# The gMLP mix in eight groups behind eight items, and the last q of each head rotated ahead of a weight split

## The chip, the cores and the metric

The kernel runs on 8 cores of one Trainium2 chip, one program for all cores and no exchange between them. The metric is device time in microseconds (us) of the slowest core, as the median of several runs. The profile shows one execution, on its slowest core, which here is core 5 of cores 0 to 7. TensorE's clock has two levels, 1.2 and 2.4 GHz; the profile gives the granted clock as a share of full speed, so 0.50 is 1.2 GHz and 1.00 is 2.4 GHz.

## The reference, cut to what matters

```python
# one layer, for 512 prompt rows and 8 x 8 sample rows that use the same weights
q, k, v, z_b, u, v_a, z_a, g_a, g_b = split(x @ w_in + b_in)     # x (rows, 2048), w_in (2048, 17408)
q, k = rope(q, pos), rope(k, pos)                                # 3 dilation groups x 8 heads x 128
o_b = merge over 3 groups of softmax(q k' / sqrt(128) + mask) v  # weights from the log-sum-exp
# branch A, the gMLP: chunks of 128 rows, 8 channel groups of 128
u, va = gelu(u), layer_norm(gelu(v_a), ln_v_g, ln_v_b)
mixed[c, i, g, :] = sum_j tril(w_s)[g, i, j] * va[c, j, g, :] + b_s[g, i]
y_a = u * mixed * silu(z_a)
y_b = o_b * silu(z_b)
merged = sigmoid(g_a) * (y_a @ w_o_a) + sigmoid(g_b) * (y_b @ w_o_b)
y = layer_norm(alpha * x + merged @ w_out, ln_g, ln_b)
```

All data is float32. The kernel keeps that precision on TensorE by splitting each weight tile and each activation into a rounded upper part and a short lower part.

## The kernel before, in words

Each core owns 72 rows (64 prompt rows and 8 sample rows) of the result, and it reads all the weights. The weights come as 168 items of 1 MB, in the order of the list ITEMS; each item is loaded in two halves of 512 KB. An item's number is n. The first 144 items are eight frames of 18 items, one frame for each head f (FRAME = 18): first k, q and v of the head's three dilation groups, and between and behind them blocks for the gates and the gMLP. In every frame the last q is at place 6 (group 0), a v at places 7 and 9, and one other item at place 8. The last 24 items are the output projections.

A half goes through three engines before TensorE reads it:

- SyncE issues the load into one of 6 half slots of `ring` (L400). It waits until VectorE has split the half that was in the slot.
- ScalarE copies the half with rounding into `wh` (L685). It waits for the load, and for TensorE to have read the half that was six halves earlier in `wh`.
- VectorE subtracts, `wl = ring - wh` (L385, in `split_half`). This also frees the slot in `ring`.

TensorE multiplies item n (L491, L493, L496 for items whose weights stand still in the array, L527 to L529 for the long items whose weights stream). ScalarE and VectorE work on the step of item n together with the halves of item n + 3 (LEAD = 3). All four engines run one program in the order of the items; there is no planner, the order on each engine is that in which the loops write the instructions, and the numbers at the top of the file (POS_..., AT_...) say behind which item something stands.

VectorE's step of a q or k item n was: add the upper and lower sums of item n (`add_upper`, L861), split the first half of item n + 3, rotate q or k by position (`turn_by_position`, L884 to L892), split the second half. TensorE computes a head's scores (`scores`, L613 to L618) behind the item at place 8, and waits there for the six rotations of the head. VectorE then masks the scores (L906) and ScalarE takes the exponentials (L770).

The gMLP mix is 8 groups of 3 float32 matmuls, 72 columns wide (L590). Each is recorded as two passes, so the mix has 48 records. The groups go to two PSUM banks, 4 and 3, four groups each. Both quarters stood behind item 79, which is place 7 of frame 4 (AT_MIX = 79), as one block. VectorE adds the bias and multiplies into `ya` (`gate_mixed`, L958 and L961), also in the step of item 79. GpSimd has multiplied `ya` by `za` before that (L475), and when `ya` is done it issues the load of the second set of gate biases (L478), 72 rows of 2048 floats, which is 590 kB. Head 4's scores write bank 3, so they wait until `gate_mixed` has read it.

Of the kernel before, what the change touches and what calls it, by code (L numbers as in the profile page):

```python
# [14 lines left out]
P = 128  # L15
# [127 lines left out]
def last_of_sum(n):  # L143

    kind, _, _, i = ITEMS[n]
    return i == {"gate": QUAD - 1, "oa": 1, "ob": 1}.get(kind, i)
# [31 lines left out]
AT_STATS = (item_no("va", 0, 3) + 2, FRAME * (LAST_VA + 1) - 1)  # L178
AT_SQRT = AT_STATS[1]
AT_NORM = (AT_SQRT, AT_SQRT + 4, AT_SQRT + 4)  # L180
AT_MIX = FRAME * MIX_FRAME + 7
AT_YA = AT_MIX + 6
AT_YB = FRAME * (HEADS - 1) + POS_PV + 1


# [18 lines left out]
TURNS = []  # L204
for _n in range(N_ALL):
    if (_f := head_at(_n, POS_VTURN)) is not None:
        TURNS += [(_n, "v", (_f, 0)), (_n, "v", (_f, 1))]
    if (_f := head_at(_n, POS_PTURN)) is not None:
        TURNS += [(_n, "p", (_f, 0)), (_n, "p", (_f, 1))]
    if _n > 0 and ITEMS[_n - 1][0] == "va":  # L210
        TURNS += [(_n, "va", ITEMS[_n - 1][2])]
    if _n == AT_MIX:
        TURNS += [(_n, "mix", 0), (_n, "mix", 1)]
    if ITEMS[_n - 1][0] == "ob" and last_of_sum(_n - 1):
        TURNS += [(_n, "m", ITEMS[_n - 1][2])]
P_TILES = (NEW_TILES, CACHE_TILES)
# [19 lines left out]
def build(nc, x_t, x_rows, w_items, bias_t, bias_gates, cache_k, cache_v, w_st, bs_rows, ln_v_g, ln_v_b, ln_g, ln_b,  # L236
# [3 lines left out]
    with ExitStack() as ctx:  # L240
# [240 lines left out]
        def _(pe):  # L481
# [59 lines left out]
            def turn_bank(i):  # L541
                if TURN_USE[i]:

                    pe.wait_ge(turn_read[bank_no(*TURNS[i][1:])], TURN_USE[i])
                return bank_of(i)

            def turn_task(i):
# [31 lines left out]
                        last = pe.transpose(bank[0:rows, t * P:(t + 1) * P], vaT[:, which % 2, t * P:t * P + rows],  # L579
                                            ident[:])  # L580
                if what == "mix":

                    pe.wait_ge(v_norm, VA_TILES)
                    pe.wait_ge(wst_masked, 1)
                    bank = turn_bank(i)
                    for g in range(4 * which, 4 * which + 4):
                        col = (g - 4 * which) * ROWS
                        for t in range(VA_TILES):
                            rows = min(P, VA_N - t * P)
                            last = mm(bank[:, col:col + ROWS], vN[0:rows, t, g * P:(g + 1) * P], wst[0:rows, t, g],  # L590
                                      start=t == 0, stop=t == VA_TILES - 1)
                if what == "m":

                    pe.wait_ge(merge_done, which + 1)
# [1 line left out]
                    for t in range(QUAD):  # L596
                        last = pe.transpose(bank[:, t * ROWS:(t + 1) * ROWS], merged[0:ROWS, which, t * P:(t + 1) * P],
                                            ident[0:ROWS, 0:ROWS])
                last.then_inc(turned, 1)

            def scores(f):

# [51 lines left out]
            for n in range(N_ALL):  # L654
                kind = ITEMS[n][0]
                {"gate": gate, "oa": branch, "ob": branch, "out": output}.get(kind, project)(n)
                while task < len(TURNS) and TURNS[task][0] == n:
                    turn_task(task)
                    task += 1
                if (f := head_at(n, POS_SCORE)) is not None:  # L660
                    scores(f)
                if (f := head_at(n, POS_PV)) is not None:
                    weigh_values(f)
# [158 lines left out]
        def _(dve):  # L822
# [178 lines left out]
            for n in range(-LEAD, N_ALL):  # L1001
                kind = ITEMS[n][0] if n >= 0 else None
                if (f := head_at(n, POS_NORM)) is not None:
                    invert_sums(f)
                if (f := head_at(n, POS_PV + 1)) is not None:
                    gate_head(f)
                if n + LEAD == 0:
                    split_x(0)

                if kind in ("oa", "ob") and last_of_sum(n):  # L1010
                    merge(n)
                for i, (m, what, _) in enumerate(TURNS):
                    if m == n and what == "m":
                        split_merged(i)
                if n in NARROW:
                    add_upper(n)
                if kind == "gate" and last_of_sum(n):
                    add_gate(n)
                for half in range(2):
                    if (m := ahead(n)) is not None:  # L1020
                        split_half(m, half)
                    if half == 0 and n == AT_YB:
                        split_y(1)
                    if n + LEAD == 0:
                        for part in X_AFTER[half]:
                            split_x(part)
                    if half == 0 and kind in ("q", "k"):
                        turn_by_position(n)
                if n < 0:
                    continue  # L1030
                if n in AT_STATS:
                    v_statistics(AT_STATS.index(n))
                for t in range(VA_TILES):
                    if n == AT_NORM[t]:
                        v_normalise(t)
                if n == AT_MIX:
                    gate_mixed(turn_no("mix", 0))
                    gate_mixed(turn_no("mix", 1))
                if (f := head_at(n, POS_SCORE)) is not None:
                    mask_scores(f)  # L1040
                if n == AT_YA:
                    split_y(0)
                if n >= N_ALL - QUADS:
                    residual(n)
# [138 lines left out]
```

## Time and profile before

| what | value |
|---|---|
| median of 3 runs | 734.42 us (731.73 to 735.86) |
| span of the profiled execution, slowest core | 729.1 us (cores from 716.0 to 729.1) |
| the median less that span | 5.3 us |
| TensorE matmul busy | 666.3 us, 91% |
| TensorE weight load busy | 541.9 us, 74% |
| VectorE busy | 541.8 us, 74% |
| ScalarE busy | 463.8 us, 64% |
| bytes moved | 196.50 MB, mean 270 GB/s |
| chain that ended last | PE 58%, DMA 17%, DVE 11%, ACT 5%, issue 5%, SP queue 3% |

The page gives the profiled execution by its span, from the first to the last instruction; the timed runs have 5.3 us more around it. In the profile PE is TensorE, DVE is VectorE, ACT is ScalarE, POOL is GpSimd and SP is SyncE. An arrow with a name behind an idle time says what the engine was waiting for. The chain that ended last is followed back from the last instruction. TensorE carries most of it, and loads of the weights most of the rest.

### The profile page before, as it was taken

The numbers are of one execution on the slowest core, as the hardware profiler recorded it, in microseconds if no ns is written. First come the engines' busy times: TensorE is split into PE (matmuls) and PEld (weight loads), VectorE is DVE, ScalarE is ACT, GpSimd is POOL, SyncE is SP. The second block draws the span as 40 slices with busy tenths as digits, with TensorE's granted clock in tenths as the row PEclk, the third lists the DMA queues.
The fourth block names the chain that finished last, engine by engine and source line by source line (L and its number), as shares of the span: only waits on it lengthen the run. The fifth ranks groups of instructions, "written<-read, shape, count | busy, mean of one in ns | idle before, by whom it ended". The sixth has DMA issues, their size and how long they took to land.

```text
span 729.1 us, 12664 instructions; the slowest of 8 cores (716.0 to 729.1 us)
## 1 busy us (share of the span) xinstructions
PE 666.3 (91%) x5024; PEld 541.9 (74%) x5024; DVE 541.8 (74%) x773; ACT 463.8 (64%) x584; POOL 13.8 (2%) x19
## 2 busy tenths in 40 slices
PE   3796999899999999979999999999999994988893
PEld 2595998789999999768986689669867972645451
DVE  3686767776688679787784778978887864788888
ACT  5653875478465965486643855886577544876762
POOL 0000012000000000000000000000000000000000
PEclk9987999989999999979998999999999997999997
DMA  8999999999679896999695999998999899999991
GB/s 254 290 244 268 248 302 288 269 297 282 199 230 308 227 307 179 302 261 311 208 336 173 242 323 268 318 292 268 309 294 300 259 253 253 296 296 322 302 341 58
DMA packets 63710, 196.50 MB, mean 270 GB/s; under 512 B 12996, under 2 KB 16452, under 8 KB 63508
## 3 DMA queue, kind: packets, MB, share of 16 engines
q1 hardware_dynamic: 62580, 191.13, 86.6%
q0 software_dynamic: 1072, 4.57, 2.2%
q8 instruction: 40, 0.66, 0.3%
q14 instruction: 18, 0.15, 0.1%
HBM read 193.28 MB, written 2.39 MB: 268 GB/s over the span
## 4 chain that ended last, share of the span: by engine, by line
PE 58%; DMA 17%; DVE 11%; ACT 5%; issue 5%; SPq 3%; DVEq 0%; ACTq 0%
PE acc L491 21%; DMA ring<-in_w_items 17%; PE acc L496 11%; PE acc L493 6%; DVE wl L385 5%; ACT wh L685 4%; PE acc L527 3%; PE acc L528 3%; PE acc L529 3%; PE score L630 3%; PE score L590 1%; SPq L400 1%; DVE rot L884 1%; PE score L618 1%; PE score L613 1%
## 5 line engine op out<-in xcount | busy, mean ns | idle before, releaser
L385 DVE TENSOR_TENSOR wl<-ring,wh 128x1024 bf16<-128x1024 f32 x336 | 404.0, 1222 | 139.0 <-ACT wh L685 136.5
L685 ACT ACTIVATE wh<-ring 128x1024 fp32r<-128x1024 f32 x336 | 346.2, 1053 | 154.6 <-DMA ring<-in_w_items 129.3
L491 PE MATMUL acc<-xhl,wh 128*128 128x144 f32 (+3 forms) x1664 | 319.2, 304 | 22.2 <-DVE wl L385 16.3
L491 PEld LDWEIGHTS acc<-xhl,wh 128*128 128x128 f32 x1664 | 239.3, 193 | 34.5 <-DVE wl L385 14.9
L496 PE MATMUL acc<-xb,wl 128*128 128x72 bf16 (+3 forms) x1664 | 149.2, 234 | 0.0
L493 PE MATMUL acc<-xhl,wh 128*128 128x392 f32 (+1 forms) x384 | 122.2, 330 | 0.0
L496 PEld LDWEIGHTS acc<-xb,wl 128*128 128x128 bf16 x1664 | 94.0, 99 | 24.6 <-issue 5.9
L527 PE MATMUL acc<-wh,xhl 128*72 128x512 f32 x128 | 74.8, 585 | 9.7 <-DVE wl L385 9.7
L493 PEld LDWEIGHTS acc<-xhl,wh 128*128 128x128 f32 x384 | 74.5, 194 | 0.1
L528 PE MATMUL acc<-wh,xhl 128*72 128x512 f32 x128 | 52.1, 407 | 0.0
L529 PE MATMUL acc<-wl,xb 128*72 128x512 bf16 x128 | 50.2, 392 | 0.0
L527 PE MATMUL score<-wh,xhl 128*72 128x512 f32 x64 | 37.6, 588 | 0.4 <-DVE wl L385 0.3
L527 PEld LDWEIGHTS acc<-wh,xhl 128*72 128x72 f32 x128 | 19.1, 150 | 24.4 <-DVE wl L385 10.5
L707 ACT ACTIVATE st<-acc,bias 128x72 f32<-128x72 f32 (+1 forms) x40 | 13.6, 341 | 24.4 <-PE acc L496 22.4
L884 DVE TENSOR_TENSOR rot<-st,sin 64x72 f32<-64x72 f32 (+2 forms) x48 | 18.3, 382 | 13.3 <-ACT st L704 12.0
L528 PE MATMUL score<-wh,xhl 128*72 128x512 f32 x64 | 25.7, 402 | 0.0
L528 PEld LDWEIGHTS acc<-wh,xhl 128*72 128x72 f32 x128 | 19.3, 150 | 8.5 <-issue 1.3
L529 PE MATMUL score<-wl,xb 128*72 128x512 bf16 x64 | 24.7, 386 | 0.0
L529 PE MATMUL acc<-wl,y 128*72 128x512 bf16 x64 | 24.2, 378 | 0.0
L529 PEld LDWEIGHTS acc<-wl,xb 128*72 128x72 bf16 x128 | 14.7, 115 | 12.4 <-issue 1.7
L527 PE MATMUL acc<-wh,y1hl 128*72 128x512 f32 x32 | 18.3, 572 | 2.9 <-DVE y1hl L385 2.9
L704 ACT ACTIVATE vT<-acc,bias 128x392 f32<-128x392 f32 x8 | 4.7, 589 | 21.8 <-PE acc L496 21.8
(132 smaller groups left out, 531.5 us busy)
## 6 DMA issues: line engine op xcount, KB each, us to landing
ring<-in_w_items SPq DMA_DIRECT2D x336, 512.0 KB, 7.1
cK<-in_cache_k SPq DMA_DIRECT2D x8, 448.0 KB, 7.5
cV<-in_cache_v SPq DMA_DIRECT2D x8, 448.0 KB, 8.3
xw<-in_x_t SPq DMA_DIRECT2D x8, 424.0 KB, 10.8
gates<-in_bias_gates POOLq DMA_DIRECT2D x2, 576.0 KB, 8.2
out_k<-kT SPq DMA_DIRECT2D x24, 36.0 KB, 5.6
out_v<-vT SPq DMA_DIRECT2D x24, 36.0 KB, 4.6
wst<-in_w_st POOLq DMA_DIRECT2D x1, 864.0 KB, 11.0
```

The lines of the kernel that those rows point to most:

```text
L385: return nc.vector.tensor_tensor(out, src, hi.bitcast(F32), ALU.subtract)
L400: sp.dma_start(ring[:, n % RING, half], w_items[n, :, half]).then_inc(w_loaded[n % RING][half], 16)
L491: mm(out, wh[:, slot, kk], upper(k), start=k == 0, stop=False)
L493: mm(out, wh[:, slot, kk], low(k), start=False, stop=False)
L496: last = mm(out[:, 0:x1.shape[-1]], wl[:, slot, kk], x1, start=False, stop=half == 1 and kk == HK - 1)
L527: mm(out, high_low(t, 0), upper, start=first and t == 0, stop=False)
L528: mm(out, high_low(t, 1), upper, start=False, stop=False)
L529: end = mm(out, short(t), rest, start=False, stop=last and t == QUAD - 1)
L630: last = mm(score[:, 0, 0:ROWS], value, pT[0:keys, t], start=t == 0, stop=t == tiles - 1)
L685: go(wh[:, s % HALVES], ring[:, n % RING, half], ACT.Copy).then_inc(w_round, 1)
L707: go(place_of(n), sums(n)[:, size:2 * size], ACT.Identity, bias=bias[:, cb:cb + 1]).then_inc(lower_put, 1)
L884: links.mark(v.tensor_tensor(rot[top, 0:size], src[bottom], sin[bottom, cols], ALU.mult))
```

## The change

Two things move; nothing is computed differently.

1. The mix: group 0 now stands behind item 71 and one further group behind each item up to 78. Group 3 ends the first quarter, behind item 74, and group 7 the second, behind item 78. `gate_mixed` follows each quarter, in the steps of items 74 and 78. The rounding and splitting of `ya` (AT_YA) move from item 85 to item 84.
2. The last q of each head: VectorE rotates it right behind `add_upper`, ahead of the split of the first half of item n + 3.

```diff
-AT_MIX = FRAME * MIX_FRAME + 7
-AT_YA = AT_MIX + 6
+MIX_FROM = FRAME * MIX_FRAME - 1
+AT_MIX = (MIX_FROM + 3, MIX_FROM + 7)
+AT_YA = AT_MIX[1] + 6
+LAST_Q = [item_no("q", 0, f) for f in range(HEADS)]
...
-    if _n == AT_MIX:
-        TURNS += [(_n, "mix", 0), (_n, "mix", 1)]
+    if _n in AT_MIX:
+        TURNS += [(_n, "mix", AT_MIX.index(_n))]
...
+            def mix_group(g):
+
+                if g == 0:
+                    pe.wait_ge(v_norm, VA_TILES)
+                    pe.wait_ge(wst_masked, 1)
+                i = turn_no("mix", g // 4)
+                bank = turn_bank(i) if g % 4 == 0 else bank_of(i)
+                col = g % 4 * ROWS
+                for t in range(VA_TILES):
+                    rows = min(P, VA_N - t * P)
+                    last = mm(bank[:, col:col + ROWS], vN[0:rows, t, g * P:(g + 1) * P], wst[0:rows, t, g],
+                              start=t == 0, stop=t == VA_TILES - 1)
+                return last
...
+                if MIX_FROM <= n < MIX_FROM + 8 and n not in AT_MIX:
+                    mix_group(n - MIX_FROM)
...
+                if n in LAST_Q:
+                    turn_by_position(n)
...
-                    if half == 0 and kind in ("q", "k"):
+                    if half == 0 and kind in ("q", "k") and n not in LAST_Q:
                         turn_by_position(n)
...
-                if n == AT_MIX:
-                    gate_mixed(turn_no("mix", 0))
-                    gate_mixed(turn_no("mix", 1))
+                if n in AT_MIX:
+                    gate_mixed(turn_no("mix", AT_MIX.index(n)))
```

TensorE before, around item 79: the rows of 136 and 272 columns are item 79, L590 is the mix, L527 to L529 begin item 80, a gate.

```order
L496 MATMUL acc<-xb,wl 128x136 x8
L491 MATMUL acc<-xhl,wh 128x272 x8
L496 MATMUL acc<-xb,wl 128x136 x8
L590 MATMUL score<-wst,vN 128x72 x24
L527 MATMUL acc<-wh,xhl 72x512
L528 MATMUL acc<-wh,xhl 72x512
L529 MATMUL acc<-wl,xb 72x512
```

TensorE now, around item 74: the mix is L604, the rows between are item 74, a q.

```order
L604 MATMUL score<-wst,vN 128x72 x3
L493 MATMUL acc<-xhl,wh 128x144 x8
L498 MATMUL acc<-xb,wl 128x72 x8
L493 MATMUL acc<-xhl,wh 128x144 x8
L498 MATMUL acc<-xb,wl 128x72 x8
L604 MATMUL score<-wst,vN 128x72 x3
```

The 24 matmuls in one row have become eight rows of three with a whole item between two of them.

VectorE before, in the steps of items 78 and 79: L861 on `st` adds the last q of head 4, L884 to L892 rotate it, L385 splits weights, L958 and L961 are `gate_mixed`.

```order
L861 TENSOR_TENSOR st<-acc,st 128x72
L385 TENSOR_TENSOR wl<-ring,wh 128x1024
L884 TENSOR_TENSOR rot<-st,sin 64x72
L885 TENSOR_TENSOR rot<-st,sin 64x72
L886 TENSOR_TENSOR stc<-st,cos 128x72
L892 TENSOR_TENSOR qT<-stc,rot 128x72
L385 TENSOR_TENSOR wl<-ring,wh 128x1024
L861 TENSOR_TENSOR vT<-acc,vT 128x136
L385 TENSOR_TENSOR wl<-ring,wh 128x1024 x2
L958 TENSOR_TENSOR za<-score,bsb 128x288
L961 TENSOR_TENSOR ya<-ya,za 128x288
L958 TENSOR_TENSOR za<-score,bsb 128x288
```

VectorE now at the same place: L870 adds, L893 to L901 rotate, L387 splits, L967 and L970 are `gate_mixed` of the second quarter.

```order
L870 TENSOR_TENSOR st<-acc,st 128x72
L893 TENSOR_TENSOR rot<-st,sin 64x72
L894 TENSOR_TENSOR rot<-st,sin 64x72
L895 TENSOR_TENSOR stc<-st,cos 128x72
L901 TENSOR_TENSOR qT<-stc,rot 128x72
L387 TENSOR_TENSOR wl<-ring,wh 128x1024 x2
L967 TENSOR_TENSOR za<-score,bsb 128x288
L970 TENSOR_TENSOR ya<-ya,za 128x288
L870 TENSOR_TENSOR vT<-acc,vT 128x136
L387 TENSOR_TENSOR wl<-ring,wh 128x1024 x4
```

The rotation now stands ahead of both splits, and the mix of the second quarter ahead of the next v, one item earlier than it did.

## Rows read from the trace of the kernel before

**Rows 1.** Stages: us, busy time of PE, PEld, DVE, ACT, POOL, then granted clock, DMA share, GB/s.

```profile
72.00:150.00 78.00, 74.85 (x705) 68.95 (x703) 56.78 (x84) 49.58 (x70) 6.71 (x5) 0.96 0.95 277
...
387.00:400.00 13.00, 13.00 (x72) 8.60 (x71) 7.43 (x15) 5.68 (x7) 0.57 (x1) 0.90 0.43 133
...
455.00:530.00 75.00, 75.00 (x527) 58.20 (x527) 61.70 (x93) 52.80 (x62) 0.00 (x0) 1.00 0.95 299
```

**Rows 2.** Stages of heads 4 and 5, ahead of place 8 and from it on.

```profile
342.20:375.60 33.40, 33.40 (x290) 30.46 (x289) 26.58 (x43) 19.41 (x24) 1.78 (x1) 1.00 0.83 264
422.50:455.90 33.40, 33.40 (x290) 30.45 (x289) 27.47 (x44) 19.27 (x24) 0.00 (x0) 1.00 0.94 297
386.20:422.50 36.30, 36.30 (x198) 23.84 (x198) 23.45 (x31) 23.75 (x29) 0.57 (x1) 0.95 0.75 206
455.90:490.70 34.80, 34.80 (x202) 23.18 (x199) 28.72 (x40) 29.46 (x35) 0.00 (x0) 1.00 0.98 304
```

**Rows 3.** Stages of the mix, L590 alone: PE, PEld, clock, DMA share, GB/s.

```profile
375.60:379.45 3.85, 3.83 (x24) 3.22 (x24) 0.98 1.02 332
379.45:386.30 6.85, 6.83 (x25) 5.70 (x24) 0.50 0.96 325
```

**Rows 4.** Waits: engine, line, releaser, us in total, times, longest.

```profile
PEld score L613 <- DVE qT L892: 12.5, 5, 6.6
...
PE acc L527 <- DVE wl L385: 9.7, 1, 9.7
...
PE acc L491 <- DVE vT L861: 4.0, 1, 4.0
```

**Rows 5.** Timeline of PE at the scores of heads 0, 1 and 5.

```profile
66.54 1.58 PE L613 MATMUL score<-kT,qT 128*72 128x392 f32 x2 [6.50 <-DVE qT L892]
...
71.03 2.09 PE L491 MATMUL acc<-xhl,wh 128*128 128x272 f32 x8
...
145.13 1.58 PE L613 MATMUL score<-kT,qT 128*72 128x392 f32 x2 [3.15 <-DVE qT L892]
...
149.61 1.18 PE L491 MATMUL acc<-xhl,wh 128*128 128x272 f32 x1
...
458.77 0.88 PE L613 MATMUL score<-kT,qT 128*72 128x392 f32 x2
...
461.06 0.69 PE L491 MATMUL acc<-xhl,wh 128*128 128x272 f32 x1
```

**Rows 6.** Timeline of VectorE ahead of the scores of heads 0, 1 and 3.

```profile
58.21 0.23 DVE L861 TENSOR_TENSOR st<-acc,st 128x72 f32<-128x72 f32 x1
64.21 1.23 DVE L385 TENSOR_TENSOR wl<-ring,wh 128x1024 bf16<-128x1024 f32 x1 [5.77 <-ACT wh L685]
...
139.36 0.22 DVE L861 TENSOR_TENSOR st<-acc,st 128x72 f32<-128x72 f32 x1
142.79 1.23 DVE L385 TENSOR_TENSOR wl<-ring,wh 128x1024 bf16<-128x1024 f32 x1 [3.21 <-ACT wh L685]
...
300.65 1.21 DVE L385 TENSOR_TENSOR wl<-ring,wh 128x1024 bf16<-128x1024 f32 x1
301.90 0.23 DVE L884 TENSOR_TENSOR rot<-st,sin 64x72 f32<-64x72 f32 x1
```

**Rows 7.** Timeline of ScalarE behind the scores of heads 0 and 1.

```profile
75.18 0.38 ACT L707 ACTIVATE vT<-acc,bias 128x136 f32<-128x136 f32 x1 [3.60 <-PE acc L496]
...
153.73 0.38 ACT L707 ACTIVATE vT<-acc,bias 128x136 f32<-128x136 f32 x1 [1.63 <-PE acc L496]
```

**Rows 8.** Timeline of GpSimd from 340 to 400 us.

```profile
354.59 1.78 POOL L475 TENSOR_TENSOR ya<-ya,za 128x576 f32<-128x576 f32 x1 [57.78 <-ACT za L717]
387.56 0.57 POOL L478 DMA_DIRECT2D gates<-in_bias_gates  x1 [31.19 <-DVE ya L961]
```

More of the change, by code:

```diff
@@ L581, in turn_task @@
                 if what == "mix":
[L583 to L591, printed above, removed]
+                    last = mix_group(4 * which + 3)
                 if what == "m":
```

## The prediction

> **What bounds the kernel now.** I read the table of busy times first, then the stages, then the waits, and last the timelines at the places that the change touches. No engine bounds the whole run; the stages differ. From 72 to 150 us the DMA queues are busy 0.95 of the time while TensorE still stands still now and then; from 455 to 530 us TensorE is busy for all of 75.00 us and DMA for 0.95 of it at 299 GB/s; from 387 to 400 us DMA is at 0.43 and TensorE at 13.00 of 13.00 [rows 1]. So the start is near what the transfers give, heads 4 to 6 are TensorE's, and there the transfers follow it closely.
>
> The two stages of heads 4 and 5 give a scale for head 4. The eight items ahead of place 8 take 33.40 us in both heads, at clock 1.00. From place 8 to the end of the frame head 4 takes 36.30 us at clock 0.95, head 5 takes 34.80 us at 1.00 [rows 2]. Both stretches hold one v, the scores, the weighted values and eight long items, so the 1.50 us between them come from the clock and from what the mix leaves behind, not from more work. Between the two stages of head 4 stands the mix, from 375.60 to 386.20 us, 10.60 us in which TensorE reads no weights of an item.
>
> **The mix.** It has 48 records. The first 24 take 3.85 us at clock 0.98; the other 24 take 6.85 us at 0.50 (the 25th counted there is one that lies across the border). TensorE had work throughout, 3.83 of 3.85 us and 6.83 of 6.85 us, and still its clock fell to the lower level 3.85 us into the block [rows 3]. So at the upper level all 48 would take 2 x 3.85 = 7.70 us.
>
> The Trainium skill (TensorE: Matmul & The Clock Gate, "Why this matters for your kernels") names idle gaps between bursts of matmuls as what lowers the clock. By that rule this block would have kept its clock and cutting it would be worth nothing; the rows disagree, and I go by them.
>
> The change puts an item between any two groups. One group is 6 records, 3.85 / 4 = 0.96 us. The items beside the groups are those that run at clock 1.00 for 33.40 us in both heads. So I take the upper level for all groups: 10.60 - 7.70 = 2.90 us saved in the block, and the 1.50 us behind it, together 4.40 us. From below the gain is 0 (the clock falls anyway); from above it is 4.40 us, as no work goes away. TensorE does not wait in this stretch, so a microsecond saved there is one saved for all that follows in the same order.
>
> What the mix now waits for: group 0 needs the normalised v and the masked w_s, both done before frame 4 begins, and nothing else. VectorE's first quarter needs GpSimd's product, L475. That ran at 354.59 us for 1.78 us, released by ScalarE's step of item 72 [rows 8], so it ends near 356.4 us, two items ahead of the step it is needed in: the first quarter comes behind item 74 and, in that step, behind an add, two splits and a rotation, and TensorE gets to item 74 three groups, 2.9 us, later than now. I cost this at nothing; if that cover were gone it would cost at most the 1.78 us. Both quarters of `gate_mixed` are moved, not added. Head 4's scores wait for the second quarter, which is behind item 78, with two items of TensorE's work between.
>
> One transfer loses its cover. The 590 kB of gate biases are issued when `ya` is done: at 387.56 us [rows 8], where DMA is at 0.43 [rows 1]. Now they come among loads like those of head 5's second stage, at 0.98 and 304 GB/s [rows 2]. At 304 / 0.98 = 310 GB/s they take 1.9 us, and that stage has 0.02 x 34.8 = 0.7 us free. The loss lies between 0 (the loads run ahead, since DMA was at 0.83 in the stage before) and 1.9 us; I take 0.4 us, nearer to zero because of that 0.83.
>
> The Trainium skill (HBM Reference, "Specifications (TRN2)") gives 358 GB/s for a core when both cores of a pair read. By it the 10.6 MB of that stage take an estimated 29.6 us of 34.8, the biases would be hidden, and the sum would be 0.4 us better. The busy share of 0.98 at 304 GB/s speaks for the tighter figure.
>
> **The rotation.** TensorE waits for rotations 12.5 us in total, in five heads [rows 4]. Two of these matter: 6.50 us in head 0 and 3.15 us in head 1. The scores then run slowly, 71.03 - 66.54 = 4.49 us and 149.61 - 145.13 = 4.48 us, against 461.06 - 458.77 = 2.29 us in head 5 [rows 5]. So the stalls and their low clock together are 9.65 + 4.39 = 14.0 us. In both heads the sum of the last q was added long before (58.21 and 139.36 us), but the split ahead of the rotation stood waiting 5.77 and 3.21 us for weights [rows 6]. The new order rotates at once, four instructions of 0.23 us, so both stalls go.
>
> How much stays? The next item needs the very weights that the split waited for. TensorE then stands before that item instead. What comes earlier is the chain behind it: ScalarE waited 3.60 us (head 0) and 1.63 us (head 1) for TensorE before it could go on with the next copies [rows 7]. This is the most that can be passed on by that way, 5.2 us. The loads behind it are at a DMA share of 0.95, which leaves 0.05 x 78 = 3.9 us from 72 to 150 us [rows 1]. So the gain lies between 0 and 5.2 us, with 14.0 us as the end that only free transfers would allow. I take 1.5 us, nearer to the row of the full DMA than to that of ScalarE's waits.
>
> In heads 2 to 7 the rotation pushes the first split, and the refill of one ring slot, back by about 4 x 0.25 = 1 us; the second split ends when it did. In head 3 the split at 300.65 us had its weights at once, so this is a real push [rows 6]. It hides behind the scores, 2.29 us of TensorE's time ahead of the item that needs the half. Without that cover it would cost up to 1 us a head, 6 us in all; I take 0. Head 3's short stall brings nothing: soon after it TensorE waits 4.0 us for the add of a v that VectorE does behind splits and mask [rows 4].
>
> **Sum.** 4.40 - 0.40 + 1.50 = 5.5 us. The profiled span is 729.1 us, so 723.6 us; the median of the runs stands 5.3 us above the span, and I keep that distance: 734.4 - 5.5 = 728.9 us.
>
> **Rivals.**
>
> *The transfers take it back.* TensorE gets ahead by 4 us, but loads in heads 5 and 6 are already busy 0.95 of the time, so it waits for weights later. For it: that share, and the 9.7 us that TensorE waits for a split near the end of head 7 [rows 4]. Against it: DMA was at 0.43 behind the mix, idle time of 0.57 x 13 = 7.4 us that the new order can fill. Its time: only the clock's loss behind the block is kept, about 1 us, 733.4 us.
>
> *The early stalls give more.* If transfers at the start still have room, the whole 5.2 us are kept: 734.4 - 4.0 - 5.2 = 725.2 us. Against it speaks the 0.95.
>
> *Slower: the clock falls in the cut mix.* If the groups between items lower the clock as the block did, items run slowly too. The price: a low half goes 6.85 / 3.85 = 1.78 times slower. The groups and items together are 33.4 + 7.7 = 41.1 us at the upper level; with half of them at the lower one they take 20.5 x 0.78 = 16 us more, less the 4.4 us lost today, so 11.6 us more than before, less 1.5 us: 744.5 us. It decides from the point where low clock covers more than about 6 us of that work. Against it: the items alone stay at 1.00 in both heads [rows 2].
>
> The Trainium skill (TensorE: Matmul & The Clock Gate, "A second HAM failure mode: psum-queue depth-cycling") tells of a kernel whose clock went up and down because TensorE paused shortly between groups that changed banks. Cut groups that change banks are such a case, so this rival has its chance from there too; the time is the one above.
>
> *The change does nothing to the clock:* TensorE falls to the lower level once, as now, and only the 1.5 us at the start come: 732.9 us.
>
> **How the numbers follow.** Chances: forecast 0.56, transfers take it back 0.20, early stalls give more 0.10, no change of the clock 0.06, slower 0.08. A measurement of this kernel can tell a difference from no change at about 0.5%, 3.7 us, so faster means under 730.7 us. The forecast's own range is 726 to 731 us, by the bounds 0 to 3 us of the early gain and 0 to 1.9 us of the biases; nearly all of it is faster. Faster: 0.54 + 0.10 + 0.02 = 0.66. The same: 0.02 + 0.17 + 0.06 = 0.25, and slower 0.01 + 0.08 = 0.09, the 0.01 for transfers that take back all of it and are pushed by the later splits besides. The range that leaves out the slower case and half of the extreme gains is 724.5 to 734.8 us.
>
> **What would show it.** Right: eight runs of three matmuls of about 0.96 us each, clock 1.00 through head 4, its two stages together near 41.1 + 34.8 = 75.9 us; TensorE without idle time ahead of the scores of heads 0 and 1, but with new short waits for weights at the items behind them. Wrong: a clock under 0.95 in head 4; waits of TensorE for splits in heads 4 to 6; scores that still wait for a rotation. The forecast fails as a whole if head 4 gets shorter and heads 5 to 7 longer by as much.

## The result and the profile after

The changed kernel takes 729.98 us, the median of 20 runs (726.13 to 790.24), beside 735.95 us for the kernel before in as many. The ratio is 0.994, with a 95% interval from 0.9917 to 0.9964, that is 4.4 us less, between 2.6 and 6.1. All ratios and all means over cores below leave out executions of which one die ran at a lower clock, and in the profile of e5 cores 0 and 1 for the same reason; medians do not, so for the experiments only the ratios are given. A second measurement of the same kernel (e9 below) gave 0.9933.

The profiled execution has its slowest core at 724.3 us (core 2; the cores lie between 712.6 and 724.3). These are lines of its page: the busy times, the clock in 40 slices, and the chain that ended last.

```profile
PE 662.0 (91%) x5024; PEld 540.3 (75%) x5024; DVE 542.0 (75%) x773; ACT 463.8 (64%) x584; POOL 13.7 (2%) x19
...
PEclk9989899999999999979999999999999997999997
...
PE 55%; DMA 19%; DVE 11%; ACT 6%; issue 6%; SPq 2%; DVEq 0%; ACTq 0%
```

TensorE is busy 4.3 us less than before (666.3 us) with the same number of instructions, so what went is time at the lower clock. These are two cores, 5 before and 2 now; over the eight cores the mean falls by 2.4 us, from 664.2 to 661.8. The chain has 3 points less of TensorE and 2 more of DMA.

The stages on core 2: first the two stretches that answer to [rows 1], then head 4 ahead of place 8 and from it on, which answer to [rows 2]. Columns: us, busy time of PE, PEld, DVE, ACT, POOL, granted clock, DMA share, GB/s.

```profile
72.00:150.00 78.00, 76.77 (x714) 71.84 (x715) 60.83 (x88) 53.43 (x74) 6.65 (x5) 0.96 0.95 290
455.00:530.00 75.00, 75.00 (x525) 58.12 (x523) 60.17 (x95) 52.89 (x63) 0.00 (x0) 1.00 0.98 296
...
338.78:378.83 40.05, 40.05 (x332) 36.09 (x331) 27.97 (x49) 20.46 (x25) 1.76 (x1) 1.00 0.82 247
378.83:413.36 34.53, 34.53 (x201) 23.13 (x199) 25.65 (x34) 25.43 (x32) 0.57 (x1) 1.00 0.97 274
```

Heads 4 to 6 are TensorE's as before. In head 4 the first stage now holds seven groups of the mix and takes 40.05 us, all of it at 1.00; the eight items alone took 33.40, so a group takes 6.65 / 7 = 0.95 us. The second stage takes 34.53 us at 1.00, where it took 36.30 at 0.95.

The mix alone (L604) over the stretch in which its groups lie, and the group ahead of frame 4 with what stands around it, from the timeline of PE:

```profile
336.00:376.50 40.50, 7.77 (x48) 6.73 (x48) 1.00 0.83 254
```

```profile
337.71 0.38 PE L531 MATMUL acc<-wl,xb 128*72 128x512 bf16 x1
337.92 0.93 PE L604 MATMUL score<-wst,vN 128*128 128x72 f32 x6
338.78 0.45 PE L493 MATMUL acc<-xhl,wh 128*128 128x392 f32 x1
```

The same 48 records took 3.83 + 6.83 = 10.66 us before [rows 3]; now 7.77 us. No gap stands ahead of the group or behind it.

GpSimd on core 2, which answers to [rows 8]: the product that the first quarter of `gate_mixed` needs, and the issue of the gate biases.

```profile
351.11 1.76 POOL L477 TENSOR_TENSOR ya<-ya,za 128x576 f32<-128x576 f32 x1 [58.28 <-ACT za L726]
380.95 0.57 POOL L480 DMA_DIRECT2D gates<-in_bias_gates  x1 [28.08 <-DVE ya L970]
```

The product ends at 352.9 us; VectorE's first quarter starts at 359.9 us and waits for nothing. The biases now come at the start of a stage with a DMA share of 0.97. On core 0 that stage holds a wait which the other cores do not have: its stage, and the wait in the timeline of PE.

```profile
384.14:420.03 35.89, 34.98 (x201) 23.04 (x199) 26.36 (x35) 25.90 (x32) 0.57 (x1) 1.00 0.97 262
```

```profile
411.58 1.67 PE L637 MATMUL score<-pT,vK 128*128 128x72 f32 x12 [0.77 <-ACT pT L765]
```

The rotation: TensorE at the scores of heads 0 and 1 on core 2, which answers to [rows 5].

```profile
61.45 0.86 PE L620 MATMUL score<-kT,qT 128*72 128x392 f32 x2
...
65.65 1.24 PE L493 MATMUL acc<-xhl,wh 128*128 128x272 f32 x8 [1.38 <-DVE wl L387]
...
73.23 1.51 PE L493 MATMUL acc<-xhl,wh 128*128 128x144 f32 x8 [1.93 <-DVE wl L387]
...
140.90 0.86 PE L620 MATMUL score<-kT,qT 128*72 128x392 f32 x2
...
143.16 1.57 PE L493 MATMUL acc<-xhl,wh 128*128 128x272 f32 x8
```

The stalls of 6.50 and 3.15 us are gone, and head 1's scores take 143.16 - 140.90 = 2.26 us instead of 4.48. In head 0 item 9 (65.65 us) now waits for its weights, and item 11 (73.23 us) too. Behind that stand VectorE and ScalarE, which answer to [rows 6, 7]:

```profile
60.83 0.23 DVE L901 TENSOR_TENSOR qT<-stc,rot 128x72 f32<-128x72 f32 x1
64.28 2.36 DVE L387 TENSOR_TENSOR wl<-ring,wh 128x1024 bf16<-128x1024 f32 x2 [3.21 <-ACT wh L694]
```

```profile
63.19 2.10 ACT L694 ACTIVATE wh<-ring 128x1024 fp32r<-128x1024 f32 x2 [6.61 <-DMA ring<-in_w_items]
```

The rotation is done at 61.06 us, 3.21 us ahead of the split, which waits for ScalarE's copy, which waits for a load. The wait has moved from the rotation to the load that was late all along. In head 1 no wait stands at the item behind the scores (143.16 us).

### The profile page after: what moved, and what is told of

It is laid out like the page before. It is cut to its first block, busy times and chain, and to the rows that moved or that the text cites. A ratio compares the mean times of both kernels' runs of the same rounds, so it can differ in the third digit from the quotient of the medians.

```text
span 724.3 us, 12663 instructions; the slowest of 8 cores (712.6 to 724.3 us)
## 1 busy us (share of the span) xinstructions
PE 662.0 (91%) x5024; PEld 540.3 (75%) x5024; DVE 542.0 (75%) x773; ACT 463.8 (64%) x584; POOL 13.7 (2%) x19
## 4 chain that ended last, share of the span: by engine, by line
PE 55%; DMA 19%; DVE 11%; ACT 6%; issue 6%; SPq 2%; DVEq 0%; ACTq 0%
DMA ring<-in_w_items 19%; PE acc L493 18%; PE acc L498 10%; PE acc L495 7%; DVE wl L387 5%; ACT wh L694 4%; PE acc L529 4%; PE acc L530 4%; PE acc L531 3%; PE score L637 3%; SPq L402 1%; DVE rot L893 1%; PE score L604 1%; PE score L573 1%; SPq L409 1%
## 5 line engine op out<-in xcount | busy, mean ns | idle before, releaser
L387 DVE TENSOR_TENSOR wl<-ring,wh 128x1024 bf16<-128x1024 f32 x336 | 403.8, 1221 | 137.4 <-ACT wh L694 134.9
L529 PE MATMUL acc<-wh,xhl 128*72 128x512 f32 x128 | 73.6, 575 | 8.7 <-DVE wl L387 8.7
L530 PE MATMUL acc<-wh,xhl 128*72 128x512 f32 x128 | 51.5, 402 | 0.0
L529 PE MATMUL score<-wh,xhl 128*72 128x512 f32 x64 | 37.2, 582 | 2.5 <-DVE wl L387 2.5
L529 PEld LDWEIGHTS acc<-wh,xhl 128*72 128x72 f32 x128 | 19.0, 148 | 23.2 <-DVE wl L387 9.8
L716 ACT ACTIVATE st<-acc,bias 128x72 f32<-128x72 f32 (+1 forms) x40 | 13.7, 342 | 29.7 <-PE acc L498 26.9
L893 DVE TENSOR_TENSOR rot<-st,sin 64x72 f32<-64x72 f32 (+2 forms) x48 | 18.3, 382 | 12.7 <-ACT st L713 11.2
L529 PE MATMUL acc<-wh,y1hl 128*72 128x512 f32 x32 | 19.3, 603 | 5.0 <-DVE y1hl L387 5.0
```

Source lines behind the costliest of these rows:

```text
L387: return nc.vector.tensor_tensor(out, src, hi.bitcast(F32), ALU.subtract)
L529: mm(out, high_low(t, 0), upper, start=first and t == 0, stop=False)
L530: mm(out, high_low(t, 1), upper, start=False, stop=False)
L716: go(place_of(n), sums(n)[:, size:2 * size], ACT.Identity, bias=bias[:, cb:cb + 1]).then_inc(lower_put, 1)
L893: links.mark(v.tensor_tensor(rot[top, 0:size], src[bottom], sin[bottom, cols], ALU.mult))
```

## The experiments

Two things are read from every run: the time, as a ratio to the kernel before, and the stages of every core, from the start of TensorE's first matmul of items 0, 9, 18, 36, 54, 72, 80 and 90. With eight cores a profile gives eight readings of a stage. The means are collected here; "low" is the number of cores whose clock fell to the lower level in the stage, (a) with the mix in one block, (b) in eight groups.

| kernels | head 0 us | of it items 9 to 17 | head 1 us | head 2 us | heads 3 and 4 us | low in head 4 |
|---|---|---|---|---|---|---|
| before (a) | 93.1 | 34.9 | 81.5 | 76.9 | 155.9 | 8 of 8 |
| changed (b) | 94.2 | 40.2 | 80.1 | 76.9 | 151.9 | 0 of 8 |
| e9, changed again (b) | 90.7 | 38.4 | 80.7 | 76.9 | 151.4 | 0 of 8 |
| e1, e10, mix alone (b) | 91.9 | 34.8 | 80.3 | 76.9 | 152.1 | 0 of 16 |
| e2, e11, rotation alone (a) | 93.1 | 40.7 | 79.2 | 76.9 | 155.7 | 16 of 16 |
| e3, two blocks | 91.4 | 38.8 | 81.1 | 76.9 | 154.3 | 4 of 8 |
| e4, e8, late tables (b) | 90.8 | 38.8 | 77.6 | 77.5 | 151.8 | 0 of 16 |
| e12, late tables, no rotation (b) | 92.3 | 34.8 | 78.1 | 77.6 | 151.9 | 0 of 8 |
| e13, late mask (b) | 93.9 | 40.5 | 78.3 | 76.9 | 152.0 | 1 of 8 |

### e1 and e10: the mix in eight groups, without the early rotation

```diff
-LAST_Q = [item_no("q", 0, f) for f in range(HEADS)]
+LAST_Q = []
```

> The changed kernel without its second part: the mix in eight groups, but the last q of each head rotated between the two splits, as before. Theory (the whole gain is the clock of the mix, the early stalls only change their place): as fast as the changed kernel, 0.994 of the kernel before, 4 to 5 us less; TensorE waits again for the rotation in heads 0 and 1, and head 2 begins at the same time, 183 to 189 us, as in both kernels. Rival (the rotation carries 1.5 us or more of the gain): 2.5 to 3 us less than before only, 0.996, and head 2 begins 1.5 us later than in the changed kernel.

> Changed kernel without the early rotation. Both theories: about 4 us below before for the mix, 0.993 to 0.995 of before if the 0.9917 measured first was partly scatter of the start, with items 9 to 17 of head 0 at 34.6 to 35.3 us on every core. By the theory it equals the changed kernel within 1.5 us; by the rival it is 3 us above it.

Measured: 0.9917 (0.9874 to 0.996) and 0.9956 (0.9912 to 1.0). Heads 3 and 4 take 152.1 us against 155.9, a gain of 3.8 us. The gain of the mix is there without the rotation, and the interval of each run holds it. The first expectation's rival, 0.996 and a head 2 that begins later than in the changed kernel, did not come in e1: its heads 0 and 1 take 171.8 us together, the changed kernel's 174.3. The time of e10 is nearer to that rival, so the time of one run does not part the two.

### e2 and e11: the early rotation alone, the mix in one block

```diff
+LAST_Q = [item_no("q", 0, f) for f in range(HEADS)]
...
+                if n in LAST_Q:
+                    turn_by_position(n)
...
-                    if half == 0 and kind in ("q", "k"):
+                    if half == 0 and kind in ("q", "k") and n not in LAST_Q:
                         turn_by_position(n)
```

> The kernel before with the second part alone: rotation of each last q ahead of both splits, mix as one block behind item 79. Theory (the early stalls only change their place): within 1 us of the kernel before, ratio 1.000; the waits for the rotation are gone, and as much waiting stands before the weights of the next three items of heads 0 and 1; clock at 0.50 in the mix as before. Rival (the rotation gains): 1.5 to 5 us less, 0.993 to 0.998. Second rival (the later first split costs up to 1 us a head): 2 to 6 us more.

> Kernel before with the early rotation alone, the mix still in one block. Theory: within 2 us of before, 0.998 to 1.001, heads 0 and 1 together within 1 us of before's. Rival: 0.9954 again, 3.4 us below before.

Measured: 0.9954 (0.9919 to 0.999) and 0.997 (0.9933 to 1.0007). The clock fell in the block of the mix on all 16 cores, as before. The ratio of e2 is the one of its rival (0.993 to 0.998), that of e11 lies between its theory (0.998 to 1.001) and its rival (0.9954), and the interval of e11 holds both; the whole time of one run does not settle it. The second rival of e2, 2 to 6 us more by the later splits, did not come. In e11 heads 0 and 1 took 170.9 us together, not within 1 us of the 174.6 of before as expected; but the kernels without the rotation also spread, from 171.8 (e1) to 174.6. The stages of all runs settle more; they are put together behind the last experiment.

### e3: the mix in two blocks of four groups

```diff
-AT_MIX = (MIX_FROM + 3, MIX_FROM + 7)
+AT_MIX = (MIX_FROM + 4, MIX_FROM + 8)
...
-                    last = mix_group(4 * which + 3)
+                    for g in range(4 * which, 4 * which + 4):
+                        last = mix_group(g)
...
-                if MIX_FROM <= n < MIX_FROM + 8 and n not in AT_MIX:
-                    mix_group(n - MIX_FROM)
```

> The changed kernel with the mix in two blocks of four groups, behind items 75 and 79, instead of eight single groups; all else as changed. If it is the unbroken length of the mix that lowers the clock: a block now ends 3.85 us after it begins, and in the kernel before the clock fell 2.9 to 5.8 us after the block began, so most cores keep 1.00 throughout, some fall late in a block, and head 4 is at most 1 us longer than in the changed kernel. If it is the mix work as such, in any dose over 2 us: the clock falls in both blocks on every core, and head 4 is 4 to 5 us longer, as before.

Measured: 0.994 (0.9906 to 0.9975). The eight cores part into two kinds. Core 0: the stages of head 4 by the same borders as above, then its two blocks in the timeline of PE.

```profile
338.14:379.22 41.08, 41.08 (x339) 36.95 (x337) 31.01 (x52) 22.26 (x28) 1.77 (x1) 1.00 0.77 241
379.22:413.80 34.58, 34.58 (x199) 23.21 (x198) 24.76 (x33) 23.98 (x29) 0.57 (x1) 1.00 0.97 271
```

```profile
355.26 3.87 PE L605 MATMUL score<-wst,vN 128*128 128x72 f32 x24
...
375.42 3.87 PE L605 MATMUL score<-wst,vN 128*128 128x72 f32 x24
```

Core 1, the same views:

```profile
331.18:375.39 44.21, 44.21 (x339) 39.78 (x337) 31.09 (x52) 22.14 (x28) 1.77 (x1) 0.92 0.72 227
375.39:411.43 36.04, 36.04 (x198) 23.90 (x198) 25.33 (x35) 24.64 (x30) 0.57 (x1) 0.96 0.90 264
```

```profile
348.30 4.51 PE L605 MATMUL score<-wst,vN 128*128 128x72 f32 x24
...
371.50 3.96 PE L605 MATMUL score<-wst,vN 128*128 128x72 f32 x24
```

The same work takes 75.66 us on core 0 and 80.25 us on core 1, with TensorE busy throughout on both. On core 0 the clock stayed at 1.00. On core 1 it fell within each block (the first took 4.51 us) and stayed low among the items behind it, so most of the price lies behind the block: 44.21 - 41.08 = 3.1 us in the first stage, of which the block itself shows 0.6. Cores 0, 4, 6 and 7 had no fall; cores 1, 2, 3 and 5 did. So two blocks keep between a third and a half of the gain on average (154.3 us for heads 3 and 4, where one block takes 155.8 and eight groups 151.9), and the fall of the clock goes with how long the mix runs in one piece. The first expectation had the direction right and the size too small: the loss against eight groups is 2.4 us and not at most 1, and 4 of 8 cores fell, each for longer than the end of a block. The 4 to 5 us of the second did not come either.

### e4 and e8: the gate tables loaded one frame later

```diff
-            pool.wait_ge(acc_done, FRAME)
+            pool.wait_ge(acc_done, 2 * FRAME)
             pool.wait_ge(x_split, X_PARTS)
             wait_short(pool, X_PARTS)
             pool.dma_start(wst[:], w_st).then_inc(gmlp_in, 16)
```

The tables are w_s, its mask, and the scale and shift of the layer norm of v, about 2 MB; GpSimd loads them and masks w_s when head 0 is done, now when head 1 is.

> The changed kernel with the 2 MB of gMLP tables (masked w_s, its mask, scale and bias of the norm) loaded one frame later, in head 2, where DMA was at 0.69 to 0.83, instead of head 1, where it was at 0.95. Theory (in heads 0 and 1 the transfers bound what the rotation can give): head 1 gets 2 to 3 us shorter, 77 to 78 us, and the whole run 2 us faster than the changed kernel, 0.991 of the kernel before. Rival (ScalarE's and VectorE's chain bounds it, not the transfers): head 1 stays at 79 to 81 us and the time at 0.994.

> The changed kernel with the gMLP tables loaded one frame later and all rotations early, once more, on the same chip as the two others. Theory: head 1 in 76 to 78 us where the clock does not fall; head 0 from 87 to 94 us without a fall behind item 9 and up to 100 us with one; the time 5 to 8 us under the kernel before, 0.990 to 0.993. Rival (the first measurement holds in full): 10 us under, 0.986.

Measured: 0.9859 (0.9797 to 0.9921) and 0.9881 (0.9821 to 0.9942). This beats the kernel before and, by the middle of the intervals, the changed kernel by about 5 us, more than the 2 us of e4's theory; e8 lies between its theory (0.990 to 0.993) and its rival (0.986). Head 1 takes 77.6 us in place of 80.1, head 2 takes 0.6 us more. I first put this down to the transfers in head 1; e13 below speaks for something else, which explains about 2 of the 5 us. The other 3 have no cause that was tried.

### e5, e12 and e7: which rotations pay beside the late tables

e5 and e12 are e4 without any early rotation; e7 has it from head 1 on, so only head 0 rotates late.

```diff
-LAST_Q = [item_no("q", 0, f) for f in range(HEADS)]
+LAST_Q = []
```

```diff
-LAST_Q = [item_no("q", 0, f) for f in range(HEADS)]
+LAST_Q = [item_no("q", 0, f) for f in range(1, HEADS)]
```

> The changed kernel with the gMLP tables loaded one frame later, and without the early rotation. In the kernels with the early rotation TensorE reaches item 9 some 4 us earlier, and items 9 to 17 then take 37 to 39 us where the clock stays at 1.00 and 40 to 47 us where it falls there, against 34.6 to 35.3 us without the rotation. Theory (the early rotation in head 0 is paid back by waits for weights and by the clock): items 9 to 17 take 35 us on every core, item 9 begins 4 us later than with the rotation, head 1 takes 78 to 79 us, and the time is within 2 us of the same kernel with the rotation. Rival (with the tables out of the way the rotation gains): 2 to 4 us slower than with it.

> Gate tables loaded one frame later, cut mix, no early rotation: the kernel whose profiled run was disturbed before. Theory (with room for transfers in head 1 the early rotation pays): 2 to 3 us above the version with the rotation, that is 0.990 of before, heads 0 and 1 together near 170.5 us against 167.5 to 169.4 us. Rival (the rotation pays nothing there either): 0.987, as the two runs with it.

> As before but with the early rotation in heads 1 to 7 and not in head 0. Theory: head 0 as without rotation (items 9 to 17 in 35 us, head 0 in 90 to 94 us on every core and none over 95), head 1 in 76 to 78 us; as fast as or up to 1 us faster than the kernel with all rotations early. Rival (head 0's rotation is the part that gains): 1.5 to 3 us slower than the kernel with all.

Measured: 0.9902 (0.9853 to 0.995) for e5, 0.991 (0.9853 to 0.9966) for e12, 0.9915 (0.9875 to 0.9954) for e7. Heads 0 and 1 together take 170.4 us in e12 and on cores 2 to 7 of e5, and 172.2 us in e7, against 169.4 and 167.5 us in e4 and e8. In e7 head 1 took 79.6 us, not the 76 to 78 expected. By the middle of the intervals these three lie 2 to 3 us above e4 and e8, which is the theory of e12 and the rival of e7: a rotation that pays in head 0. The intervals overlap, and e5, 1.5 us above e8, is by itself within the 2 us of its own theory, which said the opposite. The difference in head 0 also hangs on how many cores the clock fell on (7 of 16 in the profiles of e4 and e8). The two tallies below take this up.

### e9: the changed kernel again, beside its two parts

Nothing is edited; e9 to e12 ran together.

> The changed kernel itself, beside its two parts on one chip. Open is what the early rotation is worth on top of the cut mix: apart, the mix gave 0.9917 of before and the rotation 0.9954, together they gave 0.994. Theory (the rotation is given back in head 0 to waits for weights and to a later clock fall): this kernel lies within 1.5 us of the cut mix alone, near 0.992 to 0.994 of before; items 9 to 17 of head 0 take 37 us where the clock keeps its upper level and 39 to 44 us where it falls; heads 0 and 1 together 172.5 to 174.5 us. Rival (the rotation's own 0.9954 holds and adds up): 3 us below the cut mix alone, 0.988 of before.

Measured: 0.9933 (0.9901 to 0.9965), 1.7 us below e10: outside the 1.5 us of the theory and short of the 3 us of its rival. Inconclusive by the time alone. Heads 0 and 1 took 171.4 us together, less than the 172.5 to 174.5 of the theory. Items 9 to 17 of head 0 took 37.9 to 39.0 us on the seven cores that kept the clock there and 39.9 on the one that did not.

### e13: the tables loaded early, w_s masked late

```diff
             pool.wait_ge(gmlp_in, 32)
+            pool.wait_ge(acc_done, 2 * FRAME)
             pool.tensor_tensor(wst[:], wst[:], gmask[:].rearrange("p t (o i) -> p t o i", o=1).broadcast_to(
```

> Changed kernel, in which the 2 MB of gate tables are loaded when they were, but GpSimd masks w_s one frame later, in head 2. It parts the two reasons for the gain of the late loads: the transfers, or the mask, beside which one VectorE rotation took 3.89 us instead of 0.30. Theory (transfers): no gain, head 1 near 80 us as in the changed kernel, 0.993 to 0.994 of before. Rival (the mask's 3.6 us on VectorE in head 1): head 1 near 77.6 us, head 2 near 77.5 us instead of 76.9, 0.987 to 0.989 of before.

Measured: 0.99 (0.9864 to 0.9935). Its interval holds the ratios of the theory and of the rival, so the stages decide. Head 1 takes 78.3 us and head 2 still 76.9, not the 77.5 of the rival. So heads 1 and 2 take 155.2 us, as with the late tables (155.1), where kernels that load and mask the tables in head 1 take 157.0 (changed, e1, e2, e3, e9, e10 and e11, from 156.0 to 158.0; the kernel before takes 158.4). With the loads where they were, nearly all of head 1's gain is there: the theory of the transfers falls, and the rival holds in head 1, at 1.8 us. This rests on one profile of e13. In it head 0 took 93.9 us, ahead of the edit, where the clock fell on 6 of 8 cores; that this is why its ratio is above that of e4 is likely and not shown.

What the mask does in head 1 of the kernel before: GpSimd, and the rotation on VectorE that runs beside it.

```profile
119.57 4.60 POOL L466 TENSOR_TENSOR wst<-wst,gmask 128x1728 f32<-128x1728 f32 x1 [11.17 <-DMA gmask<-in_c_gmask]
```

```profile
120.44 3.89 DVE L884 TENSOR_TENSOR rot<-st,sin 64x136 f32<-64x136 f32 x1
124.36 0.29 DVE L885 TENSOR_TENSOR rot<-st,sin 64x136 f32<-64x136 f32 x1
```

Two instructions of one form take 3.89 and 0.29 us: the first ends 0.16 us after the mask does. VectorE stands 3.6 us, and with it the splits behind it. In e13 the mask runs in head 2. On core 0 it holds VectorE there too, a split that takes 3.63 us where the one ahead of it takes 1.23:

```profile
187.02 3.89 POOL L469 TENSOR_TENSOR wst<-wst,gmask 128x1728 f32<-128x1728 f32 x1 [78.04 <-PE acc L499]
```

```profile
185.20 1.23 DVE L387 TENSOR_TENSOR wl<-ring,wh 128x1024 bf16<-128x1024 f32 x1 [0.73 <-ACT wh L695]
188.36 3.63 DVE L387 TENSOR_TENSOR wl<-ring,wh 128x1024 bf16<-128x1024 f32 x1 [1.94 <-ACT wh L695]
```

So the place does not take the stall away. Head 2 has the room for it: it takes 76.9 us with the mask in it and without.

### All runs together: what the rotation is worth

Head 0 lies ahead of every other edit, so all profiles can be pooled there: 64 cores that rotate head 0's last q early and 46 that do not. Means over cores, with the standard error from their spread:

| head 0 | cores | items 0 to 8 us | items 9 to 17 us | head 0 us |
|---|---|---|---|---|
| late rotation | 46 | 57.5 | 34.85 | 92.4 (0.2) |
| early rotation | 64 | 52.7 | 39.6 | 92.3 (0.4) |
| of these, clock at 1.00 in items 9 to 17 | 32 | 52.2 | 38.25 | 90.4 (0.35) |
| low for 3.4 us | 4 | 53.4 | 38.5 | 92.0 (0.2) |
| low for about 6.8 us | 15 | 52.9 | 39.95 | 92.8 (0.4) |
| low for 10 us and more | 13 | 53.4 | 42.9 | 96.2 (0.6) |

By these profiles TensorE reaches item 9 earlier by 4.9 us and loses all of it by item 18. The traces show two parts of the loss. The first is the wait for weights. The stretch of items 9 to 17 on one core of each kind, core 0 of e1 (late rotation), then core 7 and core 4 of the changed kernel:

```profile
69.73:104.29 34.56, 34.56 (x373) 33.38 (x372) 24.53 (x35) 29.33 (x42) 0.00 (x0) 1.00 0.96 285
```

```profile
64.38:102.85 38.47, 35.16 (x371) 33.55 (x372) 28.46 (x40) 32.50 (x46) 0.00 (x0) 1.00 0.97 289
...
66.30:109.86 43.56, 39.84 (x371) 38.13 (x372) 28.69 (x40) 32.71 (x46) 0.00 (x0) 0.88 0.94 277
```

With the late rotation TensorE works without a gap, as if the wait for the rotation had let the loads run ahead. With the early one it stands 38.47 - 35.16 = 3.3 us on core 7, at a DMA share of 0.97, so the loads seem to set the pace. The second part is the clock: core 4 stands 3.7 us and works 39.84 us at 0.88. With the late rotation every one of the 46 cores had its stretch of low clock right at the scores, behind the stall. With the early one it is absent from items 9 to 17 on 32 cores, lies at the start of item 9 on 5, and on 27 begins 7 to 27 us behind that start, among full items, where it costs more. What decides between the two is not settled: core 7 and core 4 stand about equally long at this place.

In head 1 the early rotation takes 80.06 us (40 cores, standard error 0.3) against 80.66 (24 cores, 0.35), a gain of 0.6 us; with the late tables 78.3 against 78.0 us, none. So by the profiles the rotation is worth 0.1 + 0.6 = 0.7 us. The table's errors make that uncertain by 0.6 us; but the cores of one execution go together, and counted by profiles (eight early and six late in head 0) the error is near 0.9.

A profile is one execution. The spans of the eight cores are on record for every timed execution of the experiments, and they give more of the same comparison. Each span below is the mean over the eight cores and over all executions that the ratios use, with the standard error from the spread of the executions:

| without and with the early rotation | executions | mean span us | gain us |
|---|---|---|---|
| before and e2 | 20 and 10 | 720.9 and 719.1 | 1.8 (0.8) |
| before and e11 | 17 and 9 | 720.4 and 718.0 | 2.4 (0.7) |
| e10 and e9, both with the cut mix | 7 and 12 | 717.1 and 715.7 | 1.4 (0.8) |
| e5 and e8, both with late tables besides | 6 and 5 | 714.6 and 711.5 | 3.1 (1.1) |

All four gain, 2.0 us by their weighted mean, with an error of 0.4. (The time goes by the slowest core; its span alone gives 2.9, 1.3, 0.6 and 2.5 us.) The two readings, 0.7 and 2.0 us, are 1.3 us apart with a joint error near 1 us. So the rotation gains, and its worth lies between about 0.7 and 2 us. By the same spans the cut mix alone gains 5.0 us (e1) and 3.3 us (e10), error 0.7 each, around the 3.9 us of the stages, and both parts together 4.7 us (e9).

## Why the prediction was right, and where it was not

**The mix.** Predicted 4.40 us, measured 3.9: heads 3 and 4 take 155.8 us on the 24 cores with one block (before, e2, e11) and 151.9 us on 32 with eight groups (changed, e1, e9, e10). The step went as written: eight runs of three matmuls of 0.95 us (0.96 predicted), clock 1.00 through head 4, the two stages 40.05 + 34.53 us and one group ahead, 75.5 us in all (75.9 predicted). Of the gain, the block gave 43.5 - 41.0 = 2.5 us and the stretch behind it 36.2 - 34.7 = 1.5 us, beside the 2.90 and 1.50 of the sum; heads 3 and 4 together show 0.1 less. The 2.90 came from one core, whose block took 10.66 us; on the 24 cores it took 9.0 to 11.3 us, 10.15 on average. (Each of the two stretches from place 8 on holds nine long items, not the eight that the prediction counts; they are alike, so the comparison stands.)

The Trainium skill (TensorE: Matmul & The Clock Gate, "Why this matters for your kernels") names idle gaps between bursts as what lowers the clock. Here it fell without one: the block of the mix had no gap and the clock fell on 24 of 24 cores, in two blocks on 4 of 8. The rival that I drew from the same page of the Trainium skill ("A second HAM failure mode: psum-queue depth-cycling"), a clock that goes up and down between groups that change banks, did not come: none of the 32 cores had a low stretch in head 4, and TensorE was busy for 40.05 of 40.05 us. (Of the 40 cores of e4, e7, e8, e12 and e13 three had one, from 408 us on, some 30 us behind the last group.)

**The first quarter of `gate_mixed`** was costed at nothing, and cost nothing: 7 us lie between GpSimd's product and the step.

**The gate biases.** Predicted a loss of 0.40 us; measured at most about 0.1. The second stage takes 34.53 us on most cores and 34.66 us on average over the 32, by single waits as core 0 had. That these waits come from the biases was not tried by itself; head 5's second stage, which loads no biases, shows such waits in the kernel before too (34.59 us on six cores, 34.74 and 34.93 on two). The bound of 0 was the better choice.

**The rotation** is the step that was only half understood. Predicted 1.50 us; measured 0.7 by the profiles (error near 0.9) and 2.0 by the spans (0.4), so the size is neither confirmed nor refuted. The stalls went as predicted, and TensorE got short waits for weights in their place in head 0, as the list of signs said. But the sum took the gain from ScalarE's waits and the free DMA share only, and it left out that the stall's low clock need not go with the stall. On the 32 of 64 cores that kept the clock in items 9 to 17, head 0 took 90.4 us, 2.0 less than with the late rotation; on the other 32 it took 94.1 us, 1.7 more. How often the low clock comes back decides this term, and the prediction said nothing of it: that 1.50 us lies between the two readings is luck in that part.

**The sum** would be 3.9 - 0.1 + 0.7 = 4.5 us with the rotation of the profiles and 5.8 us with that of the spans; the ratios say 4.4 us and, for e9, 4.9 us. The forecast of 5.5 us lies within the interval of the ratio because its errors (0.5 us too much for the mix, 0.3 too much loss for the biases, and 0.8 too much to 0.5 too little for the rotation) are small beside the mix. One sum of the prediction is off: by the bounds that it names, its own range goes from 734.4 - 4.4 - 3.0 = 727.0 to 734.4 - 4.4 + 1.9 = 731.9 us, not from 726 to 731.

**The rivals.** Transfers take it back: no; heads 5 and 6 take 68.0 and 68.6 us, before 68.1 each, so what head 4 gains is kept. Early stalls give more: no, the rotation gave 0.7 to 2.0 us and not 5.2. Clock falls in the cut mix: no. No change of the clock: no.

**The late rotations of heads 2 to 7**, cost 0 by the sum: head 2 takes 76.9 us with and without, and head 3 76.1 us with and without in the kernels with one block, 76.9 with and 77.5 without in those with eight groups; no loss shows.

## What to carry to other kernels

A long run of small matmuls in one piece can lose TensorE's clock while TensorE shows no idle time, as the block of 48 records did here; look at the granted clock of that line by itself, on all cores, and spread the run between other work, in pieces as short as the order allows, before its cost is taken as fixed. A stall at a place where the transfers set the pace is a place where loads catch up: taking it away moves the wait to the next load, and the low clock that went with it may come back where it costs more, so such a gain should be taken well below what the stall cost (here 0.7 to 2 us of 14.0). And one slow operation on an engine with almost nothing to do (GpSimd was busy 2% of the time) can hold another engine; the place for it is a stage in which the wait costs nothing.

## What the runs showed of the hardware

- The clock fell in one block of 48 records (9.0 to 11.3 us) on 24 of 24 cores, in two of 24 records (3.87 us each) on 4 of 8, and in eight of 6 records (0.95 us) on none of 32, with TensorE busy in all of them. In the one block it fell 2.9 to 6.0 us behind the start and stayed low for 6.8 to 13.7 us, until 2.6 to 5.7 us behind the block's end, in the items that follow. Which property of these matmuls brings the fall (their width, the passes over 8 rows, the weight loads) was not tried.
- Cores of one execution, with the same program and data sizes, part at such a place: 75.66 and 80.25 us for the same head 4 in e3.
- A GpSimd operation of 4.60 us held a VectorE operation of 0.29 us for 3.89 us, until it ended. In e4 on core 6 the mask ran from 193.48 us for 4.12 us, and the VectorE split at 194.44 us, another form, took 4.24 us; in e13 one took 3.63 us. Which property of the operations lets them exclude each other was not tried.
